# A routed block's hidden activations are transposed inside the next block's gate and up product

## What was changed

TensorE's order becomes: the down product of block j-1, the first half of the gate and up product of block j+1, the turn of block j, the second half. The same holds for the shared blocks up to the last but one. In the loop, ScalarE writes the output of block j-1 before it splits the turned activations of block j, and VectorE transposes the rows of block j+3 and copies the indices of block j+5 before it splits them. The order of ScalarE and VectorE in the 16 shared blocks stays.

```diff
--- before.py
+++ after.py
@@ -1480,11 +1480,13 @@
                 return tuple(w[:, ds1(slot * PIECES + p), :].rearrange("q a f -> q (a f)")
                              for w in (wh, wl))
 
-            def gate_up(j, s, e):
+            def gate_up(j, s, e, turned=None):
                 pe.wait_ge(xs_split, j + 1)
                 wait(pe, hid_ready, j - 1)
                 slot = e % 2
                 for p in range(KP):
+                    if p == KP // 2 and turned is not None:
+                        turn_hidden(turned)
                     if p in (0, KP - 1) or isinstance(j, int) and j == 0:
                         ready = p + 1 if isinstance(j, int) and j == 0 or p else KP - 1
                         pe.wait_ge(piece_ready, e * PIECES + ready)
@@ -1523,24 +1525,21 @@
             pe.sem_inc(down_done, 1)
             n = pairs(pe)
             gate_up(0, 0, 0)
-            turn_hidden(0)
-            gate_up(1, 1, expert_of(pe, 1))
+            gate_up(1, 1, expert_of(pe, 1), 0)
             with pe.Fori(0, n) as i:
 
                 e0, e2 = expert_of(pe, i * 2), expert_of(pe, i * 2 + 2)
                 down(i * 2, 0, e0)
-                turn_hidden(i * 2 + 1)
-                gate_up(i * 2 + 2, 0, e2)
+                gate_up(i * 2 + 2, 0, e2, i * 2 + 1)
                 e1, e3 = expert_of(pe, i * 2 + 1), expert_of(pe, i * 2 + 3)
                 down(i * 2 + 1, 1, e1)
-                turn_hidden(i * 2 + 2)
-                gate_up(i * 2 + 3, 1, e3)
+                gate_up(i * 2 + 3, 1, e3, i * 2 + 2)
             for t in range(NT):
                 down(n * 2 + t, t % 2, NE, t)
-                if t + 1 < NT:
+                if t + 2 < NT:
+                    gate_up(n * 2 + (t + 2), t % 2, NE, n * 2 + (t + 1))
+                elif t + 1 < NT:
                     turn_hidden(n * 2 + (t + 1))
-                if t + 2 < NT:
-                    gate_up(n * 2 + (t + 2), t % 2, NE)
 
 
         @block.scalar
@@ -1602,8 +1601,8 @@
                     before = opened(act, j - 1)
                     with act.If(before > 0):
                         pieces_hi(before, 3, KP, j)
+                    output(j - 1, 1 - s, i * 16 + 16)
                     hidden_high(j, s)
-                    output(j - 1, 1 - s, i * 16 + 16)
                     with act.If(before > 0):
                         pieces_hi(before, KP, PIECES, j - 1)
                     e = opened(act, j)
@@ -1713,9 +1712,9 @@
                     before = opened(dve, j - 1)
                     with dve.If(before > 0):
                         pieces_lo(before, 3, KP)
-                    hidden_low(j, s)
                     x_turn(j + 3, 1 - s, i * 64 + (192 if d == 1 else 192))
                     x_index(j + 5, 1 - s)
+                    hidden_low(j, s)
                     with dve.If(before > 0):
                         pieces_lo(before, KP, PIECES)
                     e = opened(dve, j)
```

## What the kernel has to compute

```python
def swiglu(h, w_gate, w_up, w_down):
    return (jax.nn.silu(h @ w_gate) * (h @ w_up)) @ w_down
...
    xs = h[row_tok].reshape(n_blk, ROW_BLOCK, d)      # ROW_BLOCK = 128

    def expert_block(args):
        xb, e = args
        return swiglu(xb, e_gate[e], e_up[e], e_down[e])

    ys = lax.map(expert_block, (xs, blk_e)).reshape(n_rows, d)
    ys = ys * row_w[:, None].astype(ys.dtype)
    return jax.ops.segment_sum(ys, row_tok, num_segments=t_tok)
...
        h2 = rmsnorm(x, g_ffn).reshape(b * s, d)
        shared = swiglu(h2, s_gate, s_up, s_down)
        routed = routed_experts(h2, w_router, router_bias, e_gate, e_up, e_down)
        x = x + (shared + routed).reshape(b, s, d)
    return rmsnorm(x, g_final)
```

## Baseline

| | before |
|---|---|
| median of 3 runs | 2738.46 us |
| profiled execution, its own time | 2756.03 us |
| its span in the profile | 2754.3 us |
| mean granted TensorE clock | 0.981 of full speed |
| PE (TensorE matmuls) busy | 2636.0 us, 96% |
| DVE (VectorE) busy | 1798.8 us, 65% |
| POOL (GpSimd) busy | 1302.6 us, 47% |
| ACT (ScalarE) busy | 1215.0 us, 44% |

### One profiled run, no edit

The page is one execution under the profiler, slowest core; times in us unless marked ns, Lnnn a source line. Parts: engine busy times, 40 slices in busy tenths (PEclk is TensorE's granted clock), DMA queues, the critical chain, the costliest instruction groups (busy, mean ns, idle before and its releaser), DMA issues.

```text
span 2754.3 us, 51213 instructions
## 1 busy us (share of the span) xinstructions
PE 2636.0 (96%) x11902; PEld 2167.9 (79%) x11903; DVE 1798.8 (65%) x2519; ACT 1215.0 (44%) x1738; POOL 1302.6 (47%) x1111
## 2 busy tenths in 40 slices
PE   7999999999999999839999999999999999999997
PEld 6888888788887888727878878878887888788875
DVE  4544555555554655557867877677876777777576
ACT  3233332232233223215656656555665555556432
POOL 3000003200221013367877877777877777777611
PEclk9999999999999999959999999999999999999998
DMA  8223333343244224338979988878987888888764
GB/s 311 92 99 107 138 100 107 123 145 99 92 137 144 93 100 137 138 102 237 285 233 269 295 250 238 237 233 247 291 262 234 249 238 239 230 236 240 216 208 173
DMA packets 169901, 523.51 MB, mean 190 GB/s; under 512 B 37706, under 2 KB 43516, under 8 KB 169856
## 3 DMA queue, kind: packets, MB, share of 16 engines
q1 hardware_dynamic: 95776, 344.42, 35.1%
q0 software_dynamic: 65872, 164.37, 25.3%
q10 hardware_dynamic: 8208, 14.16, 1.5%
HBM read 434.94 MB, written 119.18 MB: 201 GB/s over the span
## 4 chain that ended last, share of the span: by engine, by line
PE 47%; issue 3%; DVE 2%; ACTq 1%; ACT 1%; DVEq 0%; another core or an unknown queue 0%; POOL 0%; DMA 0%; POOLq 0%
PE ps_gu L1472 10%; PE ps_gu L1474 10%; PE ps_gu L1473 10%; PE ps_y L1474 5%; PE ps_y L1473 5%; PE ps_y L1472 5%; PE ps_h L1519 1%; ACTq L1627 1%; DVE xt L1659 0%; ACT xh L1549 0%; DVE xl L1670 0%; DMA xs<-h_dram,gidx 0%; DVE expert_lo L1654 0%; DVE y L1732 0%
## 5 line engine op out<-in xcount | busy, mean ns | idle before, releaser
L1413 POOL DMA_INDIRECT xs<-h_dram,gidx x656 | 817.5, 1246 | 200.8 <-issue 198.0
L1472 PE MATMUL ps_gu<-expert_hi,xl 128*128 (+1 forms) x1392 | 560.1, 402 | 19.9 <-DVE xl L1670 19.1
L1474 PE MATMUL ps_gu<-expert_hi,xh 128*128 (+1 forms) x1392 | 545.5, 392 | 0.0
L1473 PE MATMUL ps_gu<-expert_lo,xh 128*128 (+1 forms) x1392 | 544.8, 391 | 0.0
L1654 DVE TENSOR_TENSOR expert_lo<-expert_raw,expert_hi 128x1024 f32 (+1 forms) x390 | 459.5, 1220 | 76.6 <-issue 40.7
L923 DVE TENSOR_TENSOR ul<-raw,uh 128x1024 fp32r<-128x1024 f32 x186 | 227.8, 1225 | 403.9 <-ACT uh L747 381.3
L1549 ACT ACTIVATE expert_hi<-expert_raw 128x1024 f32 (+1 forms) x390 | 391.4, 1054 | 67.8 <-PEq L1523 38.6
L510 PE MATMUL ps_t<-hh,ul 128*128 128x512 f32 x1024 | 402.2, 393 | 3.1 <-DVE wgl L1152 3.1
L94 POOL TENSOR_SCALAR rstd<-mean 128x1 f32<-128x1 f32 x45 | 10.0, 222 | 826.3 <-ACT junk L766 812.6
L511 PE MATMUL ps_t<-hl,uh 128*128 128x512 f32 x1024 | 399.7, 390 | 0.0
L512 PE MATMUL ps_t<-hh,uh 128*128 128x512 f32 x1024 | 399.6, 390 | 0.0
(11 more groups left out here) (266 smaller groups left out, 3934.1 us busy)
## 6 DMA issues: line engine op xcount, KB each, us to landing
expert_raw<-experts SPq DMA_DIRECT2D x396, 512.0 KB
raw<-units SPq DMA_DIRECT2D x192, 512.0 KB
xs<-h_dram,gidx POOLq DMA_INDIRECT x656
h_dram<-h ACTq DMA_DIRECT2D x17, 512.0 KB
acc_odd<-h POOLq DMA_DIRECT2D x17, 512.0 KB, 14.5
acc<-x SPq DMA_DIRECT2D x4, 2048.0 KB, 8.0
expert_raw<-acc_odd SPq DMA_DIRECT2D x16, 512.0 KB, 4.6
expert_raw<-x POOLq DMA_DIRECT2D x14, 512.0 KB, 3.6
```

The source lines that it names most:

```text
L1413: nc.gpsimd.indirect_dma_start(xs[s][:, g * DQ:(g + 1) * DQ], None, h2_quarters, bass.IndirectOffsetOnAxis(ap=gidx[s][:, g:g + 1], axis=0) ...
L1472: nc.tensor.matmul(out_, sl, vh, start=first, stop=False)
L1473: nc.tensor.matmul(out_, sh, vl, start=False, stop=False)
L1474: return nc.tensor.matmul(out_, sh, vh, start=False, stop=last)
```

## On the chip

The edit cost 2.0% of the run time.

The changed kernel takes 2794.97 us (median of 4 runs, 2792.0 to 2803.43) against 2739.97 us for the kernel before in 4 runs beside it: a ratio of 1.020, 95% interval 1.0187 to 1.0214. It is 55 us slower; 2749.5 us was forecast, and the range ended at 2764 us.

What follows compares the result with a forecast made beforehand. The prediction took TensorE to bound the expert stage, its matmuls running back to back. Its terms summed as 2738.5 - 12 + 2 + 21 = 2749.5 us, with a range of 2731 to 2764 us.

Steps and rivals of the forecast that it cites:

- The direction: Whole kernel: slower by over 0.2%, chance 0.65; faster by over 0.2% had 0.17, within 0.2% had 0.18.
- the mechanism of the closing blocks: 16 shared blocks at the end: later turn delays VectorE's addition and the down product; +1.8 us for about 12 blocks, +21 us.
- an allowance of 2 us: Routed blocks: splitting the next expert's first weight pieces now ends just before the product that needs them; +2 us.
- The gain: Expert stage: the turn's waits for late activations mostly covered, half the loss credited, with refill and clock; about -12 us.

## Review

### Why the prediction was wrong

**The direction and the mechanism of the closing blocks were right.** The forecast said that in the 16 shared blocks the turn comes 2.7 us later, that VectorE's tile addition, queued behind the split of the turned activations, comes later too, and that the down product waits for it: a cycle of 10.7 us against 8.9, 21 us in all. The trace after shows a cycle of 10.44 us and 1.78 us of idle time at the down product in eleven blocks; the shared part is 18.6 us longer (153.4 against 134.8 us). With the old order put back in these blocks alone, the ratio to the kernel before fell from 1.020 to 1.012, about 20 us.

**The main cause was in the sum as an allowance of 2 us.** The forecast said that the split of the next expert's first weight pieces "now ends just before the product that needs them". It ends after it. In 34 places, the last block of every expert with two blocks, TensorE waits before the gate and up product for the pieces' low parts: 33.5 us idle, some 43 us with what follows a wait. In 25 of them the idle time is about 0.68 us, the product starts 0.84 us late, and the block takes 0.95 us more. The other nine are longer, up to 3.0 us idle; there ScalarE had split the activations 0.66 to 2.44 us after the turn, not 0.42.

An experiment that moved the turn alone, with ScalarE and VectorE in their old order, was as slow as the whole change (1.019) and had 33 of these waits. One that moved the turn by 6 matmuls instead of 12 gave 1.36 us back, more than the 0.84 us by which a regular product was late: one wait was left, and the ratio was 0.9995 (0.9986 to 1.0005). One that split the pieces ahead of the turned activations had none of the 34, but put 58.4 us on the wait for the activations, and was slower still (1.0326).

The failed step is the slack behind these 2 us, which was guessed and not read. The trace before had it: in a two-block expert the third low piece ended at 1860.16 us and the product began at 1862.08, a slack of 1.92 us, against a shift of 12 matmuls, 2.72 us. That is 0.80 us short, and 0.84 was measured. That the two are so close is partly luck: the product starts 0.21 us after the last piece and not at once, the next turn, 0.14 us, no longer lies ahead of it, and the reordering takes 0.29 us off (the last piece ends 6.33 us after the turn, 6.62 before). With the turn moved alone, without these 0.29 us, the start was 1.12 us late. The 34 waits at 0.95 us make 32 us, and the longer ones, behind late splits by ScalarE, add some 10.

ScalarE and VectorE work through their queues in order, so that whatever stood behind the turned activations moved with them. So says the Trainium skill, "PSUM — Partial Sum Buffer", section "Engine vs sequencer instructions": the queues of these engines are strictly first in, first out. This trace agrees: ScalarE's high pieces start at 1879.88 us, behind the activations of 1878.77 and a turn at 1878.35; with the pieces first in the program they started ahead of the turn (1900.56 us against 1902.25), so it was their place in the queue that had held them.

**The gain was over-rated, at 12 us.** The waits of the turn for late activations did vanish, from 14.3 us of idle time to 0.4. But the profiled execution before took 2756.03 us, 16 us more than the median, and the forecast credited half of its waits, with what follows them, to every execution. The kernel with the turn after 6 matmuls bounds what they are worth: its trace has 1.5 us of them left, other waits of about 3 us with what follows them in the routed blocks and 3.5 us more in the shared blocks than before, and it takes as long as before. So what it covers is worth about 7 us, with 3 us of uncertainty either way, if its reordering costs nothing.

**The account.** The profiled executions are 47.4 us apart: the routed part, from its first product to the first shared down product, is 31.1 us longer (1391.4 against 1360.2 us), with some 50 us of waits and what follows them against some 20; the shared part is 18.6 us longer, and the first stage 2.3 us shorter. TensorE's clock has little part in it: its granted mean was 0.982 after and 0.981 before, and the stretches of the routed part in which matmuls start 0.43 us apart cost about 3 us after and 2 before. The medians are 55.0 us apart, because the profiled execution before lay 16.1 us above its median and the one after 8.5 us above; what the timed ones did differently no trace shows.

**The reordering was taken as free.** Alone, with TensorE as before, it costs 18 us (ratio 1.0069), and its cause isn't settled. Together with the moved turn it neither costs nor gains (1.020 with it, 1.019 without). The traces show a balance there: with it each of the 34 waits is 0.29 us shorter, 10 us in all, and nine of them are longer by 10 us in all because of late splits, of which the trace without it has none. Whether the reordering made these late or chance did isn't shown.

### What to carry to other kernels

When an instruction of the bounding engine is moved later by some time, list everything that other engines hold in their queues behind its result, and read for each, in the trace before, how long ahead of its consumer it ends; whatever has less slack than the shift becomes a wait, once for each time that it occurs. Count these by case (experts with two blocks, not blocks). Here a slack of 1.92 us against a shift of 2.72 us cost more than all waits that the shift removed; half the shift cost nothing in total. And compare the profiled execution's time with the median before its occasional waits go into a sum.

### What the runs showed of the hardware

- The kernel before took 2742.87 us on one chip and 2758.09 us on another (medians of 13 and 7 runs), 0.55% apart, nearly the whole effect of the reordering alone (0.69%). Each experiment's ratio is taken within one chip.
- In the loop, ScalarE pauses now and then with its input ready: before, the last matmul of a product ended at 1813.05 us and its sigmoid began at 1816.36, 3.3 us later. Eight idle times ahead of a sigmoid in the trace before are of this kind (releaser "remote", up to 7.3 us of idle time in all). The trace after has one there, of 0.96 us, but others ahead of the split of the turned activations: one began at 1329.20 us, 2.43 us behind a turn at 1326.77, where 0.42 us is usual. No run here tells what causes them. The Trainium skill, "Runtime: NRT & Kernel Launch", section "Instruction fetch mechanics", says that a taken branch out of the fetched pages stalls an engine until the page is loaded; no run here shows it, and the instruction queues moved 45 packets in the whole execution both before and after.
- A stalled product costs more than the idle time: after 0.68 us of idle time the block took 0.95 us more from turn to turn (9.37 to 9.42 us instead of 8.40 to 8.45).
- A turn by two 128 x 128 transposes costs the same inside a product as between two: the fourth matmul behind the turn starts 0.92 us after it in both kernels (1878.35 to 1879.27 us after, 1861.94 to 1862.86 us before).
